# Router and first gather of a two-layer encoder trunk: router weights made stationary, one float32 gather of scaled tokens

**Trace summary.** How to read it: one execution, slowest core, us unless ns; L and a number is a source line. 1 busy time by engine, 2 the same in 40 slices (tenths; PEclk the granted TensorE clock), 3 DMA queues, 4 the chain that set the end, 5 groups by cost and what they waited for, 6 DMA issues and landing times.

```text
span 1457.9 us, 18564 instructions
## 1 busy us (share of the span) xinstructions
PE 1414.0 (97%) x6613; PEld 1163.2 (80%) x6613; DVE 1154.8 (79%) x1150; ACT 987.8 (68%) x966; POOL 51.5 (4%) x71
## 2 busy tenths in 40 slices
PE   7989999999988899999999999999999999999997
PEld 6866888887766788888888888888888888888885
DVE  4684555547586798888888888889888888888997
ACT  5564643435564677787787787787778778777775
POOL 1010100000110100000000000000000000000200
PEclk9999999999999799999999999999999999999999
DMA  9422875635343399999999999999999999999993
GB/s 334 146 88 65 300 250 180 198 119 195 125 144 118 122 391 387 384 386 387 383 372 388 386 366 388 386 369 386 387 370 380 387 382 375 388 386 360 388 387 146
DMA packets 218111, 440.15 MB, mean 302 GB/s; under 512 B 7358, under 2 KB 11504, under 8 KB 218064
## 3 DMA queue, kind: packets, MB, share of 16 engines
q1 hardware_dynamic: 213424, 424.21, 80.7%
q0 software_dynamic: 3472, 11.27, 2.2%
q10 hardware_dynamic: 1168, 4.07, 0.7%
HBM read 426.93 MB, written 12.59 MB: 301 GB/s over the span
## 4 chain that ended last, share of the span: by engine, by line
PE 90%; DVE 5%; issue 2%; ACT 2%; DMA 0%; DVEq 0%; ACTq 0%
PE bank L1656 28%; PE bank L1661 28%; PE bank L1657 28%; PE bank L2245 2%; PE bank L1840 1%; PE bank L1901 1%; PE bank L2200 0%; DMA x_sb<-in_x_dram 0%; DVE w_lo L976 0%; PE bank L2208 0%; DVE key_mask L1169 0%; PE bank L1917 0%; DVE w_lo L998 0%; ACT w_hi L446 0%; PE bank L1695 0%
## 5 line engine op out<-in xcount | busy, mean ns | idle before, releaser
L998 DVE TENSOR_TENSOR w_lo<-raw,w_hi 128x2048 fp32r<-128x2048 f32 x336 | 762.7, 2289 | 102.9 <-ACT w_hi L476 102.3
L476 ACT ACTIVATE w_hi<-raw 128x2048 fp32r<-128x2048 f32 x336 | 643.4, 1919 | 159.7 <-PE bank L1661 159.6
L1656 PE MATMUL bank<-w_hi,xg_hi 128*128 128x512 f32 x896 | 354.7, 396 | 0.9 <-DVE xg_lo L1496 0.9
L1657 PE MATMUL bank<-w_hi,xg_lo 128*128 128x512 f32 x896 | 350.0, 391 | 0.0
L1661 PE MATMUL bank<-w_lo,xg_hi 128*128 128x512 f32 x896 | 240.0, 390 | 0.1
L1656 PE MATMUL bank<-w_hi,ht_hi 128*128 128x512 f32 x528 | 207.5, 393 | 3.2 <-issue 2.5
L1657 PE MATMUL bank<-w_hi,ht_lo 128*128 128x512 f32 x528 | 206.3, 391 | 0.0
L1661 PEld LDWEIGHTS bank<-w_lo,xg_hi 128*128 128x128 f32 x896 | 168.2, 188 | 35.9 <-DVE w_lo L998 0.5
L1656 PEld LDWEIGHTS bank<-w_hi,xg_hi 128*128 128x128 f32 x896 | 168.9, 188 | 35.0 <-issue 1.1
L1657 PEld LDWEIGHTS bank<-w_hi,xg_lo 128*128 128x128 f32 x896 | 169.0, 189 | 33.8
L1656 PE MATMUL bank<-w_hi,xt_hi 128*128 128x512 f32 (+3 forms) x384 | 149.6, 394 | 3.6 <-ACT w_hi L446 3.4
(11 more groups left out here) (317 smaller groups left out, 1073.6 us busy)
## 6 DMA issues: line engine op xcount, KB each, us to landing
raw<-in_od_w_gate_e_dram SPq DMA_DIRECT2D x112, 1024.0 KB, 8.1
raw<-in_od_w_up_e_dram SPq DMA_DIRECT2D x112, 1024.0 KB, 8.7
raw<-in_od_w_down_e_dram SPq DMA_DIRECT2D x112, 1024.0 KB, 8.5
raw<-in_od_w_qkv_dram SPq DMA_DIRECT2D x12, 1024.0 KB, 5.3
raw<-in_ev_w_gate_dram SPq DMA_DIRECT2D x11, 1024.0 KB, 5.2
raw<-in_ev_w_up_dram SPq DMA_DIRECT2D x11, 1024.0 KB, 5.2
raw<-in_ev_w_down_dram SPq DMA_DIRECT2D x11, 1024.0 KB, 5.1
raw<-in_ev_w_in_dram SPq DMA_DIRECT2D x6, 1024.0 KB, 12.5
```

Source lines behind the costliest of these rows:

```text
L476: act.activation(w_hi[:, g % HL, :], raw[:, g % RAW, :], ACT.Copy).then_inc(hi_ready, 1)
L998: dve.tensor_tensor(w_lo[:, g % HL, :], raw[:, g % RAW, :], w_hi[:, g % HL, :].bitcast(F32), ALU.subtract)\
L1656: pe.matmul(out_ap, l_hi, r_hi, start=first, stop=False)
L1657: pe.matmul(out_ap, l_lo, r_hi, start=False, stop=False)
```

**Old kernel.**

| what | us |
|---|---|
| median of 3 executions | 1460.18 (1458.34 to 1462.4) |
| the profiled execution | 1459.77 |
| its span | 1457.9 |
| TensorE matmul busy | 1414.0 (97%) |
| VectorE busy | 1154.8 (79%) |
| ScalarE busy | 987.8 (68%) |
| GpSimd busy | 51.5 (4%) |

**Computes.**

```python
def moe_ffn(h, w_router, w_gate, w_up, w_down):     # h: rms_norm(x) * gain, 256 x 1024
    logits = (h @ w_router).astype(jnp.float32)      # 8 experts
    top_logit, top_idx = lax.top_k(logits, TOP_E)    # TOP_E = 2
    gates = jax.nn.softmax(top_logit, axis=-1)
    combine = jnp.sum(jax.nn.one_hot(top_idx, N_EXP, dtype=jnp.float32) * gates[..., None], axis=-2)
    out = jnp.zeros_like(h)
    for e in range(N_EXP):                           # D_FF_E = 3584
        out = out + combine[..., e:e + 1].astype(h.dtype) * swiglu(h, w_gate[e], w_up[e], w_down[e])
    return out
```

**Modification.** The router's weights (8 columns) become the stationary operand and 128 tokens move, so that the logits arise as 8 x 256 in one bank; VectorE copies them out, TensorE turns them back in two transposes, and the choice of experts is made for both blocks together. Block 1 of `x` is turned in two halves, the first of them inside the last output projection. The squares, root and scaling of each block are done separately. The norm gains are multiplied on GpSimd. The scaled tokens `xn` are gathered once, in float32, in place of once each for `xn_hi` and `xn_lo`; `xg_hi` and `xg_lo` are then split from the bank. The first weight splits of job 0 are moved, and `keep_busy` issues 2, 8 and 3 products with 256 columns moving whose result nobody reads. Left out of the diff are the new semaphores, the `blocks`, `halves` and `quarters` arguments of `token_squares`, `fill_block` and `add_out`, and the move of the `iota_1` constant to the start of the program.

```diff
@@ -176,8 +176,7 @@
...
-        xn_hi = at("xn_hi", qk_at + 8192, [P, T, D], F32R)
-        xn_lo = at("xn_lo", qk_at, [P, T, D], F32R)
+        lg_t = at("lg_t", qa_at + 4096, [P, S])
...
@@ -775,31 +774,35 @@
             fill_o(1, 1, 0)
             root(HEAD_MS + 12, 4)
             hi_part(T_OUT1 + 3)
-            fill_o(1, 1, 1)
+            job_hi(0, 0)
             act.activation(ident_r, ident, ACT.Copy).then_inc(wr_split, 1)
             act.wait_ge(late_landed, 32)
             act.activation(wr_hi[:, :, :], wr[:, :, :], ACT.Copy).then_inc(wr_split, 1)
-            job_hi(0, 0)
+            fill_o(1, 1, 1)
+
+            def scale_rows(b):
+
+                act.wait_ge(rows_gained, 1 + 2 * b)
+                act.wait_ge(inv_ready, 8 + b)
+                act.activation(xn[:, b], xn[:, b], ACT.Copy, scale=stat[:, 6 + b:7 + b]).then_inc(rows_scaled, 1)
+
+            act.wait_ge(x_added, 6)
+            token_squares(6, [0])
+            root(6, 1)
             fill_block(0, lambda c: G_FFN1 + c)
+            fill_block(1, lambda c: G_FFN1 + c, [0])
+            scale_rows(0)
+            fill_block(1, lambda c: G_FFN1 + c, [1])
+            token_squares(6, [1])
+            root(7, 1)
+            scale_rows(1)
             job_hi(0, 1)
-            fill_block(1, lambda c: G_FFN1 + c)
-            act.wait_ge(x_added, 8)
-            token_squares(6)
-            root(6, 2)
-            act.wait_ge(inv_ready, 8)
-            for b in range(T):
-                act.wait_ge(rows_gained, b + 1)
-                act.activation(xn_hi[:, b], xn[:, b], ACT.Copy, scale=stat[:, 6 + b:7 + b]).then_inc(xn_split, 1)
-            job_hi(0, 2)
-
             for k in range(2):
-                act.wait_ge(hi_gathered, k + 1)
+                act.wait_ge(gathered, k + 1)
                 act.activation(xg_hi[:, 4 * k:4 * k + 4, :], B[1 + 2 * k].rearrange("p (c t) -> p c t", c=4), ACT.Copy)\
                    .then_inc(xg_hi_ready, 1)
-            for b in range(T):
-                act.wait_ge(xn_split_lo, b + 1)
-                act.activation(xn[:, b], xn[:, b], ACT.Copy, scale=stat[:, 6 + b:7 + b]).then_inc(rows_scaled, 1)
-            act.wait_ge(chosen, 2)
+            job_hi(0, 2)
+            act.wait_ge(gap_ready, 1)
             act.activation(moe_s[:, 32:34], moe_s[:, 32:34], ACT.Exp).then_inc(gate_exp, 1)
 
...
@@ -935,7 +938,10 @@
             pool.dma_start(final_gain[:, :], a["final_norm"].rearrange("(o d) -> o d", o=1).to_broadcast([P, D]))\
                 .then_inc(late_landed, 16)
             pool.dma_start(gain_row, a["od_norm_ffn"].to_broadcast([P, D])).then_inc(gain_row_landed, 16)
-
+            pool.wait_ge(gain_row_landed, 16)
+            for b, c0, n, added_so_far in ((0, 0, D, 6), (1, 0, 512, 7), (1, 512, 512, 8)):
+                pool.wait_ge(x_added, added_so_far)
+                pool.tensor_tensor(xn[:, b, c0:c0 + n], x[:, b, c0:c0 + n], gain_row[:, c0:c0 + n], ALU.mult).then_inc(rows_gained, 1)
 
...
@@ -1415,23 +1422,15 @@
             fill_o(1, 1, 0)
             head_norm(3, 1)
             lo_part(T_OUT1 + 3)
+            job_lo(0, 0)
             fill_o(1, 1, 1)
-            dve.tensor_scalar(iota_1, iota, 1.0, None, ALU.add).then_inc(iota_ready, 1)
             dve.wait_ge(wr_split, 4)
             dve.tensor_tensor(wr_lo[:, :, :], wr[:, :, :], wr_hi[:, :, :].bitcast(F32), ALU.subtract).then_inc(wr_split_lo, 1)
             add_out(1, 0)
-            job_lo(0, 0)
-            dve.wait_ge(gain_row_landed, 16)
-
-            def gain_rows_of(b):
-
-                dve.wait_ge(x_added, 6 + 2 * b)
-                dve.tensor_tensor(xn[:, b], x[:, b], gain_row, ALU.mult).then_inc(rows_gained, 1)
-
-            gain_rows_of(0)
+            inverse_root(6, 1, 1)
+            add_out(1, 1, [0])
             fill_block(0, lambda c: G_FFN1 + c)
-            add_out(1, 1)
-            gain_rows_of(1)
+            add_out(1, 1, [1])
             fill_block(1, lambda c: G_FFN1 + c)
 
...
@@ -1453,24 +1452,34 @@
             ov, cum, rank, number, last_at = (small(c, 8) for c in (120, 128, 136, 168, 176))
             this, over_e = (over_s[:, c:c + 24].rearrange("p (o e) -> p o e", o=MAX_OVER) for c in (0, 24))
 
-            def two_best(b):
-
-                dve.wait_ge(logits, b + 1)
-                link(dve.tensor_copy(lg[:, b], B[b][:, 0:8]))
-                link(dve.max(top[:, b], lg[:, b]))
-                link(dve.max_index(top_i[:, b], top[:, b], lg[:, b]))
-                link(dve.tensor_copy(pick[:, b], top_i[:, b, 0:2]))
+            dve.wait_ge(logits, 1)
+            dve.tensor_copy(lg_t[0:N_EXP, :], B[0][0:N_EXP, 0:S]).then_inc(logits_copied, 1)
+            counts["squares"] += 1
+            dve.wait_ge(squares, counts["squares"])
+            dve.tensor_scalar(stat[:, 7:8], stat[:, 7:8], 1.0, EPS, ALU.mult, ALU.add).then_inc(var_ready, 1)
+            dve.wait_ge(logits_turned, 1)
+            link(dve.tensor_copy(small(0), B[1][:, 0:T * N_EXP]))
+            for b in range(T):
+                one = dve.max(top[:, b], lg[:, b])
+            link(one)
+            for b in range(T):
+                one = dve.max_index(top_i[:, b], top[:, b], lg[:, b])
+            link(one)
+            link(dve.tensor_copy(pick, top_i[:, :, 0:2]))
+            for b in range(T):
                 dve.tensor_scalar(pick_0[:, b], iota_e, pick[:, b, 0:1], None, ALU.is_equal)
-                link(dve.tensor_scalar(tmp[:, b], iota_e, pick[:, b, 1:2], None, ALU.is_equal))
-                dve.tensor_tensor(chose_r[:, b], pick_0[:, b], tmp[:, b], ALU.add).then_inc(chosen, 1)
-
-            two_best(0)
-            inverse_root(6, 2, 2)
-            job_lo(0, 1)
-            two_best(1)
+                one = dve.tensor_scalar(tmp[:, b], iota_e, pick[:, b, 1:2], None, ALU.is_equal)
+            link(one)
+            dve.tensor_tensor(chose_r[:, :, :], pick_0, tmp, ALU.add).then_inc(chosen, 1)
+            counts["root"] += 1
+            dve.wait_ge(root_ready, counts["root"])
+            dve.reciprocal(stat[:, 7:8], stat[:, 7:8]).then_inc(inv_ready, 1)
+            counts["inverse"] += 1
+            dve.wait_ge(inv_ready, counts["inverse"])
             link(dve.tensor_tensor(gap, top[:, :, 1], top[:, :, 0], ALU.subtract))
-            link(dve.tensor_tensor(gap, gap, stat[:, 6:8], ALU.mult))
+            dve.tensor_tensor(gap, gap, stat[:, 6:8], ALU.mult).then_inc(gap_ready, 1)
             chose = chose_r[:, :, :].bitcast(F32)
+            dve.wait_ge(chosen, 1)
             dve.wait_ge(iota_ready, 1)
             dve.wait_ge(places, 1)
             for b in range(T):
@@ -1478,10 +1487,6 @@
             for b in range(T):
                 one = dve.tensor_scalar(sel[:, b, :], iota_1, spot[:, b, 0:1], None, ALU.is_equal)
             one.then_inc(sel_ready, 1)
-            for b in range(T):
-                dve.wait_ge(xn_split, b + 1)
-                dve.scalar_tensor_tensor(xn_lo[:, b], xn[:, b], stat[:, 6 + b:7 + b], xn_hi[:, b].bitcast(F32),
-                                         ALU.mult, ALU.subtract).then_inc(xn_split_lo, 1)
 
             dve.wait_ge(counted, 1)
             link(dve.tensor_scalar(ov, B[5][:, 0:8], float(P), None, ALU.is_gt))
@@ -1491,10 +1496,8 @@
                 link(dve.scalar_tensor_tensor(spot[:, b], B[6 + b][:, 0:8], 1.0, chose[:, b], ALU.add, ALU.mult))
             dve.wait_ge(routed, 1)
             n_over = dve.value_load(over[0:1, 0:1], min_val=0, max_val=MAX_OVER)
-            for k in range(2):
-                dve.wait_ge(gathered, k + 1)
-                one = dve.tensor_copy(xg_lo[:, 4 * k:4 * k + 4, :], B[2 * k].rearrange("p (c t) -> p c t", c=4))
-            one.then_inc(xg_lo_ready, 1)
+            job_lo(0, 1)
+            take_next(-1)
             job_lo(0, 2)
 
...
@@ -2167,38 +2170,46 @@
             all_of(out_half(1, 1, 1, 0))
             pe.wait_ge(x_added, 6)
             fill_block(0)
-            all_of(out_half(1, 1, 1, 1))
-
-            def router(b):
-
-                if b == 0:
-                    pe.wait_ge(wr_split_lo, 1)
-                for c in range(KC):
+            last_half = out_half(1, 1, 1, 1)
+            next(last_half)
+            pe.wait_ge(x_added, 7)
+            fill_block(1, [0])
+            all_of(last_half)
+
+            def router(b, chunks):
+
+                for c in chunks:
                     pe.wait_ge(fill_lo, FILL_MOE + KC * b + c + 1)
                     x_hi, x_lo = xt_hi[:, c, b * P:b * P + P], xt_lo[:, c, b * P:b * P + P]
-                    m = three(B[b][:, 0:N_EXP], x_hi, x_lo, wr_hi[:, c, :], wr_lo[:, c, :], c == 0, c == KC - 1)
-                m.then_inc(logits, 1)
-
-            router(0)
+                    m = three(B[0][0:N_EXP, b * P:b * P + P], wr_hi[:, c, :], wr_lo[:, c, :], x_hi, x_lo, c == 0, c == KC - 1)
+                if b == 1 and c == KC - 1:
+                    m.then_inc(logits, 1)
+
+            def keep_busy(n):
+
+                for _ in range(n):
```

(63 more changed lines are left out.)

**Forecast.** It took TensorE products to bound nearly all the span, wholly after job 0 starts. Sel -4.4 (logits -6.2, choice +1.8), gather -3.5, split +0.8 and clock -1.6 sum to -8.7 us; forecast, a little above, 1452.3, range 1449.3 to 1458.5.

**Effect.** About level: a run takes 0.43% less time than it did.

| | before | after |
|---|---|---|
| median, us | 1460.18 | 1452.45 (1450.83 to 1457.53) |
| ratio | 1 | 0.9957, interval 0.9946 to 0.9968 |
| profiled execution, us | 1459.77 | 1456.86 |
| its span | 1457.9 | 1455.0 |
| TensorE busy | 1414.0 | 1414.5 |

What follows compares the result with a forecast made beforehand.

Steps and rivals of the forecast that it cites:

- An earlier start of the first job comes through to the end: Job 0, starting at 496.7 us: everything after is TensorE-bound, so an earlier start reaches the end almost whole.
- Logits 6.2 us sooner: Router ahead of job 0: block 1 half turned early and few columns per load, logits near 479.5 us, 6.2 sooner.
- Turning the logits back and the joint choice cost 1.8 us more: Between router and gather: copying, turning back and joint choice add about 1.8 us; sel near 484.3 instead of 488.7 (-4.4).
- One float32 gather of 16 products takes 3.6 us in place of 7.10: Gather ahead of job 0: 16 float32 products of 128 columns at full clock take 3.6 us against 7.10 (-3.5).
- Splitting the second half of the gathered tokens behind the gather costs 0.8 us: Between gather and first product: this split now follows the gather on ScalarE and VectorE, +0.8 us.
- The sum: All forecast changes ahead of and at the start of job 0 added together: -8.7 us.
- The first products run at full clock: -1.6 us: Start of job 0: if the clock stays at 2.4 GHz, the first 3.3 us of products take half (-1.6).
- GpSimd has slack for the norm gains: Scaling of tokens ahead of the gather: GpSimd's multiply has slack and lies off the path; no size given.
- The rival: the clock falls, the fillers hold the counts back, 1460 us: Clock falls near 480 us: slow fillers delay place counts, gather 7.2 us, first product 496.4, total 1460; same 0.21.
- the likeliest case: Whole kernel: predicted time 1452.3 us, put a little above the summed -8.7 us; chance of faster 0.75.

Runs made afterwards that it cites:

- the second set of runs: The changed kernel run again with no edit, beside the kernel before on the same chip: 1452.41 us against 1460.28, ratio 0.9949.

**Why the prediction was right.**

The main cause of the measured outcome is a shorter stretch ahead of the first expert job: from the first transpose of block 0 to the first product of that job it took 18.6 us in place of 25.2, and the 943 us from the first turn in that job to the end did not change. The new chain without the filler products kept 4.0 of the 6.6 us; the fillers, which hold the clock at 2.4 GHz to the end of the gather, gave the other 2.6 (2.8 by the medians, 1455.21 against 1452.41). So the new chain has the larger part. Its router, with 128 columns moving, kept the clock even without fillers, so this part is not free of the clock. Fillers in the old kernel gave nothing in the time (ratio 1.000) and 1.0 us in the stretch: its router then ran at 2.4 GHz, but VectorE, with a weight split between the two choices of experts, finished `sel`, the 0/1 matrix of the gather, 17.2 us after the first transpose as before. Its second gather still ran at half clock, so what a clock held to the end would give the old order stays open.

- *An earlier start of the first job comes through to the end.* Right: 943.1 or 943.2 us in every kernel profiled.
- *Logits 6.2 us sooner.* They came 5.8 us sooner. Of the parts taken back one by one, the router's operands cost most: with the 8 expert columns moving again, and the rest of the change kept, the clock fell during the router, the choice was made 2.3 us later, the fillers behind it ran at half speed and held the next products back, and the first product came 3.9 us later in all. Turning block 1 by halves is worth 0.6 us.
- *Turning the logits back and the joint choice cost 1.8 us more.* They cost 1.5.
- *One float32 gather of 16 products takes 3.6 us in place of 7.10.* It took 3.84. The reading of the trace was right that a float32 product shows as two records of about 0.11 us at full clock, so the one gather has as many records (32) as the two float32r gathers had; what halves its time is the clock. Without the fillers it took 6.44 us. With two gathers at full clock, 4.4 us in all, the stretch grew by 1.9 us, as VectorE had 2.4 us more to do ahead of the last copies and TensorE waited 3.3 us for them.
- *Splitting the second half of the gathered tokens behind the gather costs 0.8 us.* It cost 1.0, from 0.85 to 1.8 us between gather and first product, in the way that was forecast: a copy of 0.60 us on ScalarE and a split of 0.69 on VectorE in place of one copy of 0.70. The sum left out that the product starts 0.46 us behind the last of them in place of 0.13.
- *The first products run at full clock: -1.6 us.* This step missed in the profile: the clock fell to 1.2 GHz at the start of job 0, and the first product to the first turn took 18.0 us as before. With eight fillers in the gap ahead of them the clock stayed at 1.00 and it took 16.4. The size was right, the condition was not met.
- *GpSimd has slack for the norm gains.* Right. Its multiplication of 128 x 1024 and the first half of block 1 took 3.77 us together, the last half 1.28, which was over at 481.65 us, 5.0 us before ScalarE scaled that block:

```profile
473.86 3.77 POOL L944 TENSOR_TENSOR xn<-x_sb,gain_row 128x1024 f32<-128x1024 f32 x2 [10.09 <-DVE x_sb L1074]
480.37 1.28 POOL L944 TENSOR_TENSOR xn<-x_sb,gain_row 128x512 f32<-128x512 f32 x1 [2.74 <-DVE x_sb L1074]
```

  VectorE had taken 1.22 us for each block of 1024, so GpSimd takes about twice as long (1.28 for 512). The Trainium skill, page "GPSIMD Engine Reference", section 3.1 (Elementwise — side-by-side cycle accounting), has a ratio of 1.96 for a float32 addition of two tensors; this trace, with a multiplication, comes near it at 2.1.
- *The rival: the clock falls, the fillers hold the counts back, 1460 us.* Its mechanism is real: with the old router operands the ten fillers took 4.27 us at half speed and held the counts back by 1.9 us. But that kernel took 1456.0 us and not 1460, since the fillers brought the clock back before the gather; the rival had the gather at half speed as well.

The sum was -8.7 us, the likeliest case -7.9; the median fell by 7.7 us, and by 7.9 in the second set of runs. The profiles show 6.6 of it. The rest, about 1 us, is not settled: the stretch ahead of the change took 471.5 to 475.8 us in ten profiles, longest where the clock was down longest in the attention of layer 0, and the executions of the changed kernel at or under its median report a mean clock of 0.991 to 0.993 against 0.988 in the profiled one. A clock that holds at the first products in those executions would give it (1.6 us at most); none of them was profiled. The closeness of 1452.45 to the predicted 1452.3 is in that part luck.

**What to carry to other kernels.**

When TensorE's clock is down in a stretch with many small steps, find out first what holds the chain there: fillers on TensorE gained nothing while VectorE's order of work held it, and 2.6 us once that was shortened. Streaming 128 columns against a stationary operand of 8 kept the clock in this router where 8 columns against 128 did not, and paid for the copy and the turn back. Fillers stand in TensorE's queue, so the length to give them is that of the wait they cover at the lower clock, or they delay what comes behind.

**What the runs showed of the hardware that was not expected.**

- The same 1.8 us of idle TensorE ahead of job 0 was followed by 1.2 GHz in three profiles (the changed kernel twice, the one without fillers) and by 2.4 GHz in two (block 1 turned whole, old router operands). So an idle time of that length does not decide by itself whether the clock falls.
- In a router with 8 columns moving the clock fell while TensorE's records stood back to back: 4.00 of 4 us busy at a granted 0.51, and 4.00 of 4 in the stretch before it. In the old kernel with fillers the router's products, also with 8 columns moving, ran through at 1.00, and it fell right behind them, in the fillers. A busy share of 1 in the profile is no sign that the clock will hold.
- In the attention of layer 0, untouched by the change, the clock's fall moved the start of the changed part by up to 4 us between profiles (471.5 to 475.8 us). At 140 to 145 us it fell in five of the seven profiles of the changed kernel and its variants and in none of the three of the old kernel; with one profile of most of them, whether that is chance is not shown. A difference of this size has to be read from a stretch and not from two spans.
